# The gate's low-rank projection in one decoder layer: fp32 products in four column tiles in place of three-way split products

## The chip, the cores and the metric

One core of a Trainium2 chip runs one program: a whole layer of a hybrid decoder, for 1024 tokens of width 1024 and 256 memory tokens. The metric is the device time of one execution in microseconds (us), as the median of several runs.

## The reference, cut to what matters

```python
x = x + 0.5 * swiglu(rmsnorm(x, ffn1_norm), w_gate1, w_up1, w_down1)
h = rmsnorm(x, mix_norm)
sq, sk, sv, gq, gk, gv, gg, glr, mq = split(h @ w_in)        # glr has 16 columns, the others 128 to 512
log_a = log_sigmoid(glr @ w_gate_up + b_gate) / 16           # the forget gate of the linear attention (gla)
...
x = x + concat(swa(sq, sk, sv), gla(gq, gk, gv, gg, log_a), mem_attention(mq, mem)) @ w_out
x = x + 0.5 * swiglu(rmsnorm(x, ffn2_norm), w_gate2, w_up2, w_down2)
```

The change touches glr, the 16 low-rank columns of the combined projection, and the product with `w_gate_up` (16 x 128) behind it.

## The kernel before, in words

The program has four stages in a row: the first FFN (to about 655 us), the projection (to about 850), the mixing of the three attention groups (to about 980), and the second FFN. Activations lie with the feature on the partitions: `xT` is x transposed, eight contraction tiles k of 128 features by 1024 tokens, in fp32. Wide products take an operand apart into a high and a low part (`hT_hi`, `hT_lo`, `p_hi`, `p_lo`, type fp32r) and add three products, which is `split_product`: hi by hi on line 56, then lines 57 and 58. ScalarE makes the high part, VectorE (or GpSimd) the low one.

The projection's weights come in 19 units of 128 columns, in the order of the list `PROJ`: v, gv0, gv1, then glr as unit 3, gk as unit 4, gq as unit 5, and so on. Each unit goes through one of three slots: SyncE loads it into `p_raw` (line 1211), ScalarE writes `p_hi` (`unit_scalar`, line 1230) and VectorE writes `p_lo` (`unit_vector`, line 1240; GpSimd does units 0 to 2). The unit of glr holds its 16 columns and 112 of the next part, whose results are not used.

The order of the work is written out by hand. `groups` lists the products: eight groups of v (one for each 128 tokens, index 0 to 7), then glr for the two halves of 512 tokens (index 8 and 9), gk (10 and 11), gq, and so on. TensorE (`proj_tensor`), ScalarE (`proj_scalar`) and VectorE (`proj_vector`) each walk this list. Four PSUM banks are used in turn, so group i waits until group i - 3 or an earlier one has been taken (`proj_taken`). `prefetch` says at which group ScalarE and VectorE prepare a unit: unit u goes to the last group that used its slot, which for units 3, 4 and 5 is group 7, the last of v; ScalarE begins there when that group's products are done (`proj_ready`). A product of glr is scaled by the token's 1/rms (`rstd`) into `glu` by VectorE (line 1534). Two groups later TensorE multiplies it by `gate_up_w` (line 1423), and VectorE and ScalarE make `log_a` of that.

`p_ready` counts units that are prepared. TensorE waits on it before a group (unit u wants u + 1), and SyncE waits on it before it loads unit u into its slot (u - 2).

At the program's start SyncE issues the loads of x and of the first FFN weights, then the small constants (`consts`, line 2195), `gate_up_w` among them, then the further FFN weights.

Of the kernel before, what the change touches and what calls it, by code (L numbers as in the profile page):

```python
# [9 lines left out]
F32 = mybir.dt.float32  # L10
# [6 lines left out]
P = 128  # L17
D = 1024
T = 1024
KT = D // P  # L20
# [13 lines left out]
ROW = 3 * P  # L34
GLA_HEADS = 4
GLA_DK, GLA_DV, GLA_RANK, GLA_TAU = 32, 64, 16, 16.0
LEVELS = 8
SPLITS = LEVELS - 1
MASKED = -1e30
# [21 lines left out]
def build(nc, x_in, mem_in, w_gate1, w_up1, w_down1, w_proj, w_mem, w_out, w_gate2, w_up2, w_down2, gains_in,  # L61
# [3 lines left out]
    with ctx:  # L65
# [18 lines left out]
        gate_bias = sb("gate_bias", [P, P])  # L84
        head_of = sb("head_of", [P, GLA_HEADS])
        diag_of = sb("diag_of", [P, NB, GLA_HEADS])
        gate_up_w = sb("gate_up_w", [GLA_RANK, P])
        masks = sb("masks", [P, SPLITS, HEAD], U8)
        rstd_tok = sb("rstd_tok", [P, KT + 2])

# [23 lines left out]
        for f, order in enumerate((PARTS, PARTS[4::-1] + PARTS[5:])):  # L114
            for c, r in enumerate(order):
# [33 lines left out]
            144 * KB, ("kT", [P, T], F32), ("mkT", [P, 2, MEM], F32), ("mv", [P, 2, 2 * P], F32),  # L149
            ("vg", [P, NB, 3 * P], F32), ("gqk", [P, 2, T], F32), ("log_a", [P, NB, P], F32), ("ggT", [P, 2, T], F32))  # L150
        p_hi, p_lo = place(120 * KB, ("p_hi", [P, 3, D], F32R), ("p_lo", [P, 3, D], F32R))
        p_raw = place(184 * KB, ("p_raw", [P, 3, D], F32))[0]
        (PT1, spans, Pg1, A_T0, A_T1, decays, edges, k_hat_tok, state, span_end, chunk_decay, row_max, shift, sink_shift,
         sink_exp, row_sum, row_inv) = place(
# [48 lines left out]
        x_landed = [sem(f"x_landed{i}") for i in range(8)]  # L203
        consts = [(mem_gain[:], mem_gain_in), (head_gains[:], head_gains_in),
                  (sinks[:], sinks_in.rearrange("(a n) -> a n", a=1).to_broadcast([P, SWA_HEADS])),
                  (gate_bias[:], gate_bias_in.rearrange("n a -> a n").to_broadcast([P, P])), (gate_up_w[:], gate_up_in),
                  (ident[:], ident_in), (head_ones_raw[:], head_ones_in)]
        NCONST = len(consts)
        h_hi_ready = sem("h_hi_ready")
# [1007 lines left out]
        def unit_scalar(act, u):  # L1217
# [11 lines left out]
            wait(act, proj_ready, unit_free(u))  # L1229
            nc.scalar.activation(p_hi[:, s, :], p_raw[:, s, :], ACT.Copy).then_inc(p_hi_ready, 1)  # L1230

        def unit_vector(dve, u, engine=None):
            s = u % 3
            dve.wait_ge(p_hi_ready, u + 1)
            if u == NPROJ:
                dve.wait_ge(k_gated, NB)
                dve.wait_ge(edge_ready, NB)
            if NPROJ < u < NPROJ + 3:
                dve.wait_ge(o_ready, NB)
            (engine or nc.vector).tensor_tensor(p_lo[:, s, :], p_raw[:, s, :], p_hi[:, s, :].bitcast(F32),  # L1240
                                    ALU.subtract).then_inc(p_ready, 1)
# [106 lines left out]
        def delayed(i):  # L1348
# [7 lines left out]
                return ("norm", normed.index((n, h)))  # L1356
            return None

        def proj_tensor(pe):
            for i, (n, h) in enumerate(groups):  # L1360
                us = units_of(n)
                for u in us:
                    pe.wait_ge(p_ready, u + 1)
                if i < 4:
                    pe.wait_ge(down_added, x_final(0, i, 1))
                wait(pe, proj_taken, i - 3)
                if i == NG - 2:
                    pe.wait_ge(diag_taken, 1)
                if i == NG - 1:
                    spans_of(pe, 0)  # L1370
                    pe.wait_ge(proj_taken, NG - 2)
                    pe.wait_ge(head_normed, len(normed))
                    scores(pe, 0, 0)
                    scores(pe, 1, 0)
                if n in ("mv", "mk0", "mk1"):
                    pe.wait_ge(mem_split, 2)
                for k in range(KT):
                    kc = slice(k * P, (k + 1) * P)
                    if n == "v":
                        pe.wait_ge(h_ready, split_count(1, k, h // 4))  # L1380
                        tok = slice(h * P, (h + 1) * P)

                        mm = split_product(nc, ps[:, i % 4, 0:3 * P], hT_hi[:, k, tok], hT_lo[:, k, tok],
                                           p_hi[:, 0:3, kc], p_lo[:, 0:3, kc], k == 0, k == KT - 1)
                    elif n == "mv":
                        tok = slice(h * P, (h + 1) * P)
                        mm = split_product(nc, ps[:, i % 4, 0:2 * P], memT_hi[:, k, tok], memT_lo[:, k, tok],
                                           p_hi[:, 0:2, kc], p_lo[:, 0:2, kc], k == 0, k == KT - 1)
                    elif n in ("mk0", "mk1"):
                        s = us[0] % 3  # L1390
                        mm = split_product(nc, ps[:, i % 4, 0:MEM], p_hi[:, s, kc], p_lo[:, s, kc],
                                           memT_hi[:, k, :], memT_lo[:, k, :], k == 0, k == KT - 1)
                    else:
                        s = us[0] % 3
                        cols = slice(h * HALF, (h + 1) * HALF)
                        mm = split_product(nc, ps[:, proj_bank(i), :], p_hi[:, s, kc], p_lo[:, s, kc],
                                           hT_hi[:, k, cols], hT_lo[:, k, cols], k == 0, k == KT - 1)
                mm.then_inc(proj_ready, 1)
                if i == 1:

                    pe.wait_ge(sumsq_added, sumsq_count(1))
                    pe.wait_ge(down_added, Base(1).evict)
                    for t in range(NB):
                        mm = nc.tensor.matmul(ps[:, 5, t:t + 1], rstd[:, t * P:(t + 1) * P], ones[:, 0:1],
                                              start=True, stop=True)
                    mm.then_inc(tok_summed, 1)
                    norm_sum(pe, 1)
                if i == NB - 1:

                    pe.wait_ge(mem_split, MEM_FOLDED)  # L1410
                    pe.wait_ge(mem_normed, 1)
                    for t in range(2):
                        nc.tensor.matmul(ps[:, 5, KT + t:KT + t + 1], memT[:, 0, t * P:(t + 1) * P], ones[:, 0:1],
                                         start=True, stop=True)
                    nc.tensor.matmul(ps[:, 4, 0:MEM], ones[:, :], memT[:, 0, :], start=True, stop=True
                                     ).then_inc(mem_summed, 1)
                small = delayed(i)
                if small and small[0] == "gate":
                    g = small[1]
                    pe.wait_ge(proj_taken, gi[("glr", g)] + 1)  # L1420
                    pe.wait_ge(mem_normed, 3)
                    for t in range(4):
                        mm = nc.tensor.matmul(ps[:, 4 + g, t * P:(t + 1) * P], glu[0:GLA_RANK, g, t * P:(t + 1) * P],
                                              gate_up_w[:, :], start=True, stop=True)
                    mm.then_inc(gate_ready, 1)
                elif small:
                    j = small[1]
                    if j < 2:
                        pe.wait_ge(gate_summed, 2)
                    head_sum(pe, j, width(j))  # L1430
                if i == gi[("k", 1)]:
                    pe.wait_ge(gains_scaled, 4)
                    pe.wait_ge(pool_product, 1)
                    for t in range(NB):
                        mm = nc.tensor.matmul(ps[:, 6, t * GLA_HEADS:(t + 1) * GLA_HEADS], ggT[:, 0, blk(t)], head_of[:, :],
                                              start=True, stop=True)
                    mm.then_inc(diag_summed, 1)
# [61 lines left out]
        def proj_vector(dve):  # L1499
# [4 lines left out]
            for i, (n, h) in enumerate(groups):  # L1504
# [6 lines left out]
                    dve.wait_ge(mem_normed, 3)  # L1511
                for u in prefetch.get(i, []):
                    unit_vector(dve, u)
                if i == NG - 1:
                    dve.wait_ge(bias_landed, 16)
                    bias_max(dve, 0, 0)
                    bias_max(dve, 1, 0)
                    gate_edges(dve, 0)
                    denominators(dve, 0, 0)
# [11 lines left out]
                    ins = nc.vector.scalar_tensor_tensor(out=gqk[:, 0, cols], in0=bank, scalar=float(GLA_DK) ** -0.5,  # L1531
                                                         in1=rstd[:, cols], op0=ALU.mult, op1=ALU.mult)
                elif n == "glr":
                    ins = nc.vector.tensor_tensor(glu[0:GLA_RANK, h, :], bank[0:GLA_RANK, :],
                                                  rstd[0:GLA_RANK, cols], ALU.mult)
                else:
                    at = {"gk": lambda: gqk[:, 1, cols], "k": lambda: kT[:, cols],
                          "g": lambda: ggT[:, int(n[2]), cols], "m": lambda: mqT[:, int(n[2]), cols],
# [24 lines left out]


        prefetch = {}
        for u in range(3, NPROJ):
            prefetch.setdefault(last_group[u - 3] - 1, []).append(u)


# [616 lines left out]
        def _(sp):  # L2186
# [4 lines left out]
            for q in ("21", "12", "22"):  # L2191
                for x in range(2):
                    load_w(sp, 0, x, q, 0)
            for dst, src in consts:
                sp.dma_start(dst, src).then_inc(const_landed, 16)
            ffn_sync(sp, 0)
# [35 lines left out]
        def _(pool):  # L2232
            nc.gpsimd.memset(eps[:], EPS).then_inc(const_set, 1)
            nc.gpsimd.memset(ones[:], 1.0).then_inc(const_set, 1)
            nc.gpsimd.memset(rel_bias[:], MASKED).then_inc(const_set, 1)
            pool.wait_ge(bias_row_ready, 1)
            pool.dma_start(bias_dram.rearrange("(h p u) -> h p u", h=SWA_HEADS, p=P),
                           bias_row[:].unsqueeze(1).to_broadcast([SWA_HEADS, P, ROW])).then_inc(bias_stored, 16)
# [221 lines left out]
```

## Time and profile before

| | us |
|---|---|
| median of 3 runs | 1708.91 |
| lowest and highest | 1707.11, 1709.62 |
| the profiled execution, its own time | 1708.84 |
| its span in the trace | 1707.0 |
| TensorE (PE) busy in the span | 1687.6 |

The span is the trace's time from the first instruction to the last; the execution's own time is 1.84 us longer. PE is TensorE's matmuls, PEld its weight loads, DVE is VectorE, ACT ScalarE, POOL GpSimd, SP SyncE. A matmul's record begins when it starts and ends, by a model, when its last column is out, so records of neighbouring matmuls overlap and their distance from start to start is what each costs. An fp32 matmul leaves two records, an fp32r one leaves one. In the shapes of a record, 128\*32 means 128 rows by 32 columns of the array.

### The profile page before, as it was taken

To read this page: it belongs to the slowest core of one execution; us is meant where nothing else is said; L and a number is where in the kernel's file an instruction comes from. 1 tells how busy PE (TensorE), PEld (TensorE's weight loads), DVE (VectorE), ACT (ScalarE), POOL (GpSimd) and SP (SyncE) were. 2 spreads that over 40 slices of the span, in tenths; PEclk is the share of its full clock that TensorE was granted. 3 is DMA by queue.
4 is the path that set the end of the run, shared out by engine and by line. 5 is a ranking of instruction groups with operands and counts; after the bars stand their busy time and mean duration, and the time that the engine had idled before them with its cause. 6 is when DMAs were issued, how large, how long until landed. Compare 5 with 4: busy or idle time off the path is not lost.

```text
span 1707.0 us, 24818 instructions
## 1 busy us (share of the span) xinstructions
PE 1687.6 (99%) x8287; PEld 1379.9 (81%) x8287; DVE 1122.2 (66%) x1575; ACT 726.3 (43%) x1367; POOL 551.2 (32%) x451
## 2 busy tenths in 40 slices
PE   9999999999999999999989999999999999999999
PEld 6788888888888889888756688888888888888887
DVE  7975555555499597348888864985555555569654
ACT  5533333333344464233368722443333333344442
POOL 0454445544130133012157512155544444310000
PEclk9999999999999999999999999999999999999999
DMA  7342232233774532120100122222233322584434
GB/s 207 71 149 99 92 104 92 98 108 119 265 248 142 160 99 75 62 74 26 37 2 2 50 88 101 73 99 93 104 110 118 114 95 92 176 286 155 133 109 165
DMA packets 101693, 191.69 MB, mean 112 GB/s; under 512 B 11491, under 2 KB 13972, under 8 KB 101612
## 3 DMA queue, kind: packets, MB, share of 16 engines
q1 hardware_dynamic: 100528, 188.48, 32.8%
q0 software_dynamic: 848, 2.10, 0.9%
q8 instruction: 47, 0.77, 0.2%
q14 instruction: 34, 0.28, 0.1%
q10 hardware_dynamic: 236, 0.06, 0.0%
HBM read 139.74 MB, written 50.86 MB: 112 GB/s over the span
## 4 chain that ended last, share of the span: by engine, by line
PE 92%; DVE 3%; ACT 1%; POOL 1%; issue 1%; DVEq 0%; ACTq 0%
PE ps L56 29%; PE ps L58 29%; PE ps L57 29%; PE ps L1701 1%; PE ps L1629 1%; ACT glu L1834 1%; POOL Pg L2001 1%; DVE loT L376 1%; PE ps L1619 1%; PE ps L1750 0%; DVE ring L505 0%; PE ps L1738 0%; PE ps L1724 0%; DVE qg L1908 0%; DVE A_T L1924 0%
## 5 line engine op out<-in xcount | busy, mean ns | idle before, releaser
L505 DVE TENSOR_TENSOR ring<-w_raw,ring 128x512 fp32r<-128x512 f32 x240 | 238.3, 1008 | 218.7 <-ACT ring L500 218.4
L56 PE MATMUL ps<-hiT,ring 128*128 128x512 f32 x672 | 261.5, 389 | 1.5 <-DVE ring L505 1.5
L58 PE MATMUL ps<-hiT,ring 128*128 128x512 f32 x672 | 261.4, 389 | 0.0
L57 PE MATMUL ps<-loT,ring 128*128 128x512 f32 x640 | 249.0, 389 | 0.0
L56 PE MATMUL ps<-down_ring 128*128 128x512 f32 x616 | 239.6, 389 | 0.0
L57 PE MATMUL ps<-down_ring 128*128 128x512 f32 x616 | 239.6, 389 | 0.0
L58 PE MATMUL ps<-down_ring 128*128 128x512 f32 x616 | 239.6, 389 | 0.0
L56 PE MATMUL ps<-hiB,ring 128*128 128x512 f32 x576 | 224.9, 390 | 0.0
L58 PE MATMUL ps<-hiB,ring 128*128 128x512 f32 x576 | 224.1, 389 | 0.0
L500 ACT ACTIVATE ring<-w_raw 128x512 fp32r<-128x512 f32 x240 | 150.4, 628 | 165.0 <-PE ps L58 162.0
L879 ACT ACTIVATE down_ring<-down_raw 128x512 fp32r<-128x512 f32 x176 | 108.9, 629 | 225.6 <-DMA down_raw<-act_dram 183.7
L883 DVE TENSOR_TENSOR down_ring<-down_raw,down_ring 128x512 fp32r<-128x512 f32 x176 | 124.8, 718 | 111.3 <-ACT down_ring L879 111.1
L521 POOL TENSOR_TENSOR w_raw<-w_raw 128x512 f32<-128x512 f32 x40 | 58.3, 1461 | 299.3 <-DVE ring L505 283.9
L57 PE MATMUL ps<-loB,ring 128*128 128x512 f32 x384 | 149.4, 389 | 0.0
L56 PEld LDWEIGHTS ps<-hiT,ring 128*128 128x128 f32 x672 | 126.1, 188 | 28.1 <-DVE ring L505 1.9
L58 PEld LDWEIGHTS ps<-hiT,ring 128*128 128x128 f32 x672 | 126.1, 188 | 26.3
L57 PEld LDWEIGHTS ps<-loT,ring 128*128 128x128 f32 x640 | 120.1, 188 | 24.9
L56 PEld LDWEIGHTS ps<-down_ring 128*128 128x128 f32 x616 | 115.6, 188 | 24.1
L57 PEld LDWEIGHTS ps<-down_ring 128*128 128x128 f32 x616 | 115.6, 188 | 24.0
L58 PEld LDWEIGHTS ps<-down_ring 128*128 128x128 f32 x616 | 115.6, 188 | 23.9
L56 PE MATMUL ps<-hT_hi,p_hi 128*128 128x512 f32 x320 | 126.1, 394 | 1.6 <-DVE p_lo L1240 1.6
L56 PEld LDWEIGHTS ps<-hiB,ring 128*128 128x128 f32 x576 | 108.1, 188 | 22.8 <-issue 0.5
(270 smaller groups left out, 3023.3 us busy)
## 6 DMA issues: line engine op xcount, KB each, us to landing
down_raw<-act_dram SPq DMA_DIRECT2D x154, 256.0 KB, 2.7
w_raw<-in_w_gate SPq DMA_DIRECT2D x88, 256.0 KB, 3.0
w_raw<-in_w_up SPq DMA_DIRECT2D x88, 256.0 KB, 3.2
act_dram<-actT SPq DMA_DIRECT2D x88, 256.0 KB, 2.0
act_dram<-act SPq DMA_DIRECT2D x66, 256.0 KB, 2.0
wd<-in_w_down SPq DMA_DIRECT2D x44, 256.0 KB, 4.8
wd_mirrored<-in_w_down SPq DMA_DIRECT2D x33, 256.0 KB, 4.4
p_raw<-in_w_proj SPq DMA_DIRECT2D x15, 512.0 KB, 3.6
```

The costliest lines, as they stand in the source:

```text
L56: nc.tensor.matmul(out, w_hi, x_hi, start=first, stop=False, skip_group_check=resumed)
L57: nc.tensor.matmul(out, w_hi, x_lo, start=False, stop=False, skip_group_check=resumed)
L58: return nc.tensor.matmul(out, w_lo, x_hi, start=False, stop=last, skip_group_check=resumed)
L376: nc.vector.tensor_tensor(part_lo_of(f, r, j), part_source(f, r, j), part_hi_of(f, r, j).bitcast(F32), ALU.subtract).then_inc(part_ready, 1)
L500: nc.scalar.activation(ring[:, e % RING, 0, :], op_source(e), ACT.Copy).then_inc(op_hi, 1)
L505: nc.vector.tensor_tensor(ring[:, e % RING, 1, :], op_source(e), ring[:, e % RING, 0, :].bitcast(F32), ALU.subtract).then_inc(op_ready, 1)
L521: nc.gpsimd.tensor_tensor(w_of(x, "11"), w_of(x, "11"), w_of(x, "21"), ALU.subtract).then_inc(w_summed, 1)
L879: nc.scalar.activation(down_ring[:, down_slot(k), 0, :], down_source(f, k), ACT.Copy).then_inc(op_hi, 1)
L883: nc.vector.tensor_tensor(down_ring[:, down_slot(k), 1, :], down_source(f, k), down_ring[:, down_slot(k), 0, :].bitcast(F32), ALU.subtract ...
L1619: mm = nc.tensor.matmul(ps[:, score_bank(u, n) + g, at], qT[r, 2 * u + jj, blk(n)], kT[r, keys], start=True, stop=True)
L1629: mm = nc.tensor.matmul(ps[:, SPAN_BANK + c, :], log_a[:, n, :], spans[:, 4 * c:4 * c + 4, :], start=True, stop=True)
L1701: tr = nc.tensor.transpose(ps[:, TURN_BANK[u] + kt, i * P:(i + 1) * P], P_of[u][:, i, kt * P:(kt + 1) * P], ident[:, :])
```

## The change

- The unit of glr is no longer split into a high and a low part. Instead VectorE multiplies 32 of its 128 columns by the norm's gain into an fp32 tile `w_rank` (`rank_weights`, one instruction over 128 x 256 elements), inside its pass over group 4. That instruction counts as the unit's `p_ready`. It waits for the load of unit 3 and for nothing else.
- For glr TensorE multiplies `w_rank` by `xT`, both in fp32 (`rank_products`): for each half of the tokens 8 matmuls of 32 output columns by 512 tokens. Contraction tiles 2g and 2g + 1 add up in the partitions 32g to 32g + 31 of the bank, so that four partial sums lie side by side on 128 partitions.
- The four partial sums are added by the product behind: `gate_up_w` becomes 128 x 128, with the 16 rows repeated at the partitions 0, 32, 64 and 96 and zeros between, and line 1423's matmuls contract over 128 partitions instead of 16. VectorE's `glu` instruction covers 128 partitions instead of 16.
- `gate_up_w` is cleared by GpSimd at the start, SyncE waits for that before the constants, and loads it with four DMAs instead of one.

```diff
+RANK_ROWS = 32
-        gate_up_w = sb("gate_up_w", [GLA_RANK, P])
+        gate_up_w = sb("gate_up_w", [P, P])
+        w_rank = place(176 * KB, ("w_rank", [P, KT, RANK_ROWS], F32))[0]
...
-                  (gate_bias[:], gate_bias_in.rearrange("n a -> a n").to_broadcast([P, P])), (gate_up_w[:], gate_up_in),
+                  (gate_bias[:], gate_bias_in.rearrange("n a -> a n").to_broadcast([P, P])),
+                  *[(gate_up_w[g:g + GLA_RANK, :], gate_up_in) for g in range(0, P, RANK_ROWS)],
...
+        RANK_UNIT = PROJ.index("glr")
+        RANK_AT = 4
+        def rank_weights(dve):
+            s = RANK_UNIT % 3
+            dve.wait_ge(p_landed[s], 16 * (RANK_UNIT // 3 + 1))
+            nc.vector.tensor_tensor(w_rank[:], p_raw[:, s, :].rearrange("p (k c) -> p k c", c=P)[:, :, 0:RANK_ROWS],
+                                    gains[:, 1, :].unsqueeze(2).to_broadcast([P, KT, RANK_ROWS]), ALU.mult
+                                    ).then_inc(p_ready, 1)
...
-            dve.wait_ge(p_hi_ready, u + 1)
+            dve.wait_ge(p_hi_ready, u + 1 - (u > RANK_UNIT))
...
+        def rank_products(i, h):
+            for kk in range(2):
+                for g in range(P // RANK_ROWS):
+                    k = 2 * g + kk
+                    mm = nc.tensor.matmul(ps[g * RANK_ROWS:(g + 1) * RANK_ROWS, proj_bank(i), :], w_rank[:, k, :],
+                                          part(xT, k, h), start=kk == 0, stop=kk == 1)
+            return mm
...
-                for k in range(KT):
+                if n == "glr":
+                    mm = rank_products(i, h)
+                for k in range(0 if n == "glr" else KT):
...
-                        mm = nc.tensor.matmul(ps[:, 4 + g, t * P:(t + 1) * P], glu[0:GLA_RANK, g, t * P:(t + 1) * P],
+                        mm = nc.tensor.matmul(ps[:, 4 + g, t * P:(t + 1) * P], glu[:, g, t * P:(t + 1) * P],
...
+                if i == RANK_AT:
+                    rank_weights(dve)
...
-                    ins = nc.vector.tensor_tensor(glu[0:GLA_RANK, h, :], bank[0:GLA_RANK, :],
-                                                  rstd[0:GLA_RANK, cols], ALU.mult)
+                    ins = nc.vector.tensor_tensor(glu[:, h, :], bank, rstd[:, cols], ALU.mult)
...
-        for u in range(3, NPROJ):
+        for u in range(RANK_UNIT + 1, NPROJ):
...
+            sp.wait_ge(const_set, 4)
...
+            nc.gpsimd.memset(gate_up_w[:], 0.0).then_inc(const_set, 1)
```

On TensorE, at the end of the groups of v (lines 56 to 58 over 384 columns), there stood before the small sums over the memory tokens (1413 and 1415) and then the first split product of glr:

```order
L58 MATMUL ps<-p_hi,hT_lo 128x384
L1413 MATMUL ps<-ones,memT 128x1 x2
L1415 MATMUL ps<-memT,ones 128x256
L56 MATMUL ps<-hT_hi,p_hi 128x512
L57 MATMUL ps<-hT_lo,p_hi 128x512
L58 MATMUL ps<-hT_hi,p_lo 128x512
```

Now there stand, after the same sums, the 16 products of `rank_products`, and then the first split product of gk (all lines are numbered one higher or more):

```order
L59 MATMUL ps<-p_hi,hT_lo 128x384
L1438 MATMUL ps<-ones,memT 128x1 x2
L1440 MATMUL ps<-memT,ones 128x256
L1378 MATMUL ps<-xT,w_rank 32x512 x16
L57 MATMUL ps<-hT_hi,p_hi 128x512
L58 MATMUL ps<-hT_lo,p_hi 128x512
L59 MATMUL ps<-hT_hi,p_lo 128x512
```

The 48 split products of glr are gone, and the 16 new ones take their place; nothing else in TensorE's row changes its place.

On VectorE, from the groups of v (`vg`) over the low parts of the next units (`p_lo`) to the two takings of glr (`glu`), there stood before:

```order
L1524 TENSOR_SCALAR vg<-ps,rstd_tok 128x384 x3
L1125 RECIPROCAL rstd<-ps 128x512 x2
L1524 TENSOR_SCALAR vg<-ps,rstd_tok 128x384 x4
L1240 TENSOR_TENSOR p_lo<-p_raw,p_hi 128x1024 x3
L1524 TENSOR_SCALAR vg<-ps,rstd_tok 128x384
L1509 RECIPROCAL rstd_tok<-ps 128x2
L1510 RECIPROCAL memT<-ps 128x256
L1534 TENSOR_TENSOR glu<-ps,rstd 16x512
L1240 TENSOR_TENSOR p_lo<-p_raw,p_hi 128x1024
L1534 TENSOR_TENSOR glu<-ps,rstd 16x512
```

Now the same stretch reads:

```order
L1551 TENSOR_SCALAR vg<-ps,rstd_tok 128x384 x3
L1128 RECIPROCAL rstd<-ps 128x512 x2
L1551 TENSOR_SCALAR vg<-ps,rstd_tok 128x384
L1242 TENSOR_TENSOR w_rank<-p_raw,gains 128x256
L1551 TENSOR_SCALAR vg<-ps,rstd_tok 128x384 x3
L1254 TENSOR_TENSOR p_lo<-p_raw,p_hi 128x1024 x2
L1551 TENSOR_SCALAR vg<-ps,rstd_tok 128x384
L1534 RECIPROCAL rstd_tok<-ps 128x2
L1535 RECIPROCAL memT<-ps 128x256
L1561 TENSOR_TENSOR glu<-ps,rstd 128x512
L1254 TENSOR_TENSOR p_lo<-p_raw,p_hi 128x1024
L1561 TENSOR_TENSOR glu<-ps,rstd 128x512
```

One of the three low parts is gone from behind the groups of v, and the new weights stand after the fourth taking of v. On ScalarE the three `p_hi` of that place become two.

## Rows read from the trace of the kernel before

**Rows 1.** The page: engine totals, and the chain that ended last, by engine.

```profile
PE 1687.6 (99%) x8287; PEld 1379.9 (81%) x8287; DVE 1122.2 (66%) x1575; ACT 726.3 (43%) x1367; POOL 551.2 (32%) x451
PE 92%; DVE 3%; ACT 1%; POOL 1%; issue 1%; DVEq 0%; ACTq 0%
```

**Rows 2.** The view by windows, around glr: length, each engine's busy time, then granted clock.

```profile
694.40:707.20 12.80, 11.21 (x50) 9.11 (x49) 6.43 (x7) 2.88 (x5) 0.00 (x0) 1.00 0.36 123
```

**Rows 3.** Waits of PE from 640 to 850: total us, times, longest.

```profile
PE ps L56 <- DVE p_lo L1240: 1.6, 1, 1.6
```

**Rows 4.** Timeline around glr: start, us, engine, line, operation, [idle before].

```profile
693.85 2.95 ACT L1230 ACTIVATE p_hi<-p_raw 128x1024 fp32r<-128x1024 f32 x3 [22.34 <-PE ps L58]
693.95 0.68 PE L1415 MATMUL ps<-memT,ones 128*128 128x256 f32 x2
694.93 3.50 DVE L1240 TENSOR_TENSOR p_lo<-p_raw,p_hi 128x1024 fp32r<-128x1024 f32 x3 [4.69 <-ACT p_hi L1230]
696.21 0.50 PE L56 MATMUL ps<-hT_hi,p_hi 128*128 128x512 f32 x1 [1.59 <-DVE p_lo L1240]
696.32 0.19 PEld L57 LDWEIGHTS ps<-hT_lo,p_hi 128*128 128x128 f32 x1
...
698.95 1.74 DVE L1510 RECIPROCAL memT<-ps 128x256 f32<-128x256 f32 x1
...
707.25 0.39 PE L56 MATMUL ps<-hT_hi,p_hi 128*128 128x512 f32 x1
```

**Rows 5.** Timeline near 14 us, and the same line's durations: fp32 over 512 columns.

```profile
14.21 7.13 PE L2359 MATMUL ps<-squares,ones 128*128 128x512 f32 x16 [0.56 <-ACT squares L2263]
...
L2359 PE MATMUL ps<-squares,ones x32: 592/592/967, 5.5 to 20.8; 128*128 128x512 f32 x32
```

**Rows 6.** Timeline in the mixing: four matmuls side by side in column tiles (L1714).

```profile
865.76 1.13 PE L1619 MATMUL ps<-kT,qT 64*128 64x256 f32 x8 [0.39 <-ACT decays L1802]
866.83 0.32 PE L1714 MATMUL ps<-vg,k_hat_tok 128*32 128x64 f32 x8
867.08 0.44 PE L1701 MATMUL ps<-ident,rstd 128*128 128x128 f32 x2
...
866.83 0.16 PEld L1714 LDWEIGHTS ps<-vg,k_hat_tok 128*32 128x32 f32 x8 [0.33 <-issue]
```

**Rows 7.** L1714's records in flight at 866.87, 866.90 and 866.92.

```profile
L1714 PE MATMUL ps<-vg,k_hat_tok x4: 243/243/243, 866.8 to 866.8; 128*32 128x64 f32 x4
...
L1714 PE MATMUL ps<-vg,k_hat_tok x5: 219/243/243, 866.8 to 866.9; 128*32 128x64 f32 x5
...
L1714 PE MATMUL ps<-vg,k_hat_tok x8: 219/231/243, 866.8 to 866.9; 128*32 128x64 f32 x8
```

**Rows 8.** Timeline: two matmuls (four records) side by side in tiles of 64 columns.

```profile
868.10 0.65 PE L1738 MATMUL ps<-glu,vg 128*64 128x256 f32 x4
```

**Rows 9.** VectorE at groups 3 and 4 of v; and a group of 128 x 256.

```profile
680.30 0.62 DVE L1524 TENSOR_SCALAR vg<-ps,rstd_tok 128x384 f32<-128x384 f32 x1
681.31 0.62 DVE L1524 TENSOR_SCALAR vg<-ps,rstd_tok 128x384 f32<-128x384 f32 x1 [0.39 <-PE ps L58]
...
L1529 DVE TENSOR_TENSOR mkT<-ps,memT 128x256 f32<-128x256 f32 x2 | 0.8, 419 | 0.0
```

**Rows 10.** SyncE's load of unit 3 with the two next ones.

```profile
649.91 1.80 SPq L1211 DMA_DIRECT2D p_raw<-in_w_proj  x3
```

**Rows 11.** The chain of waits: the gate's product, and fp32 transposes of 128 x 128.

```profile
712.85 1.08 PE ps L1423 x8
...
875.50 1.11 PE ps L1701 x8
```

**Rows 12.** Timeline of the start: constants, the load behind them, its reader, GpSimd.

```profile
13.85 0.52 SPq L2195 DMA_DIRECT2D gate_up_w<-in_gate_up  x1
15.36 0.43 SPq L468 DMA_DIRECT2D w_raw<-in_w_gate  x1
...
49.58 0.61 ACT L500 ACTIVATE ring<-w_raw 128x512 fp32r<-128x512 f32 x1
...
0.93 0.10 POOL L2235 MEMSET rel_bias<- 33x8 f32 x1
```

## The prediction, made before the changed kernel ran

> **What bounds the kernel now.** I read the page first: TensorE is busy for 99% of the span, and the chain that ended last runs over it for 92% [rows 1]. So a microsecond less of TensorE's own work should be a microsecond of the time, if nothing else is late at that place. The place is glr, between the groups of v and gk. The waits of TensorE from 640 to 850 us have one line only: 1.6 us in front of a split product, released by VectorE's `p_lo` [rows 3]. The windows say the same of glr's stretch: in 12.8 us TensorE is busy 11.21, VectorE 6.43, ScalarE 2.88, and the granted clock is 1.00, the 2.4 GHz level [rows 2]. The timeline shows how the wait comes about [rows 4]: ScalarE begins the three high parts (units 3, 4, 5) at 693.85, when the last group of v is done, VectorE begins the low parts at 694.93, and the first product of glr can start at 696.21, after 1.59 us of idle TensorE. The first product of gk starts at 707.25. Between these two lie glr's 48 split products, so one costs (707.25 - 696.21) / 48 = 0.230 us.
>
> What I have to find is when gk will start. Everything behind gk is released by work before it, not by a time of its own, so I expect the rest to move by what gk moves.
>
> **Removed.** 48 split products, 11.04 us, and the wait of 1.59 us in front of them, which belongs to unit 3's high and low part. The small sums over the memory tokens end at 693.95 + 0.68 = 694.63 [rows 4]. One high part on ScalarE and one low part on VectorE go as well (3.50 / 3, about 1.2 us, for the latter); they mattered only through the wait.
>
> **Added on TensorE.** 16 fp32 matmuls over 512 columns, 32 records. Price of one record: line 2359 has 16 records in 7.13 us, the last of them 0.592 long, so (7.13 - 0.592) / 15 = 0.436 us from start to start [rows 5]; an fp32 matmul over 512 columns costs 0.872. One after another the 16 would take 13.95 us, more than the 11.04 that they replace. So the change lives on how many of them run at once.
>
> The trace has one line with just this form, line 1714: four fp32 matmuls in 128 x 32 tiles, each into other partitions of one bank, with different weights and different moving data, but with 64 columns. Its eight records take 0.32 us in all [rows 6]. In turn they would start 0.436 x 64 / 512 = 0.0545 apart, and the last would start after 0.38. In fact four records are in flight by 866.87, the fifth begins by 866.90, and all eight run in the window from 866.92 [rows 7]: the first record of each of the four tiles starts at once, then the second of each. I call that a round. Two tiles of 64 columns side by side do the same with 256 columns: four records in 0.65 us [rows 8], where two rounds of 0.218 and the end of the last one would make that, and four in turn would not.
>
> `rank_products` gives eight rounds: two halves, two contraction tiles for each column group, two records. At the full rate that is 8 x 0.436 = 3.49 us. From 866.83 to the fifth record's 866.90 to 866.91 is about 0.08 us where 64 columns need 0.0545, so a round at 64 columns costs 0.025 more than its streaming. I add it as a fixed cost of a round (8 x 0.025 = 0.20), since it comes in between columns, and not as a factor of 1.47. Bounds: 0 and the factor, which would make 5.13.
>
> The tile shape changes twice. Line 1714 starts 0.06 us before the modelled end of the line ahead (865.76 + 1.13 = 866.89) [rows 6]; so glr starts at about 694.63 - 0.06 = 694.57. Behind it the next line starts at 867.08, 0.16 after the last records' 866.92, of which 0.0545 are streaming: 0.1 us for leaving. Then gk can start at 694.57 + 3.49 + 0.20 + 0.10 = 698.36.
>
> **What else must be there in time.** (a) `w_rank`: VectorE makes it between the takings at 680.30 (0.62 long) and 681.31, in front of which it idles 0.39 us now. The nearest instruction, 128 x 256 out of two operands, takes 0.419 [rows 9]; with strided reading it may be double, and then the taking at 681.31 comes 0.4 us later, which TensorE wants only for group 8, after 694. The wait in front of it is for unit 3's load, issued from 649.91 on [rows 10]; queued behind it are only the takings of v. It is ready 13 us before TensorE wants it. (b) Unit 4's low part, for gk: it is now the first in the row, so it is done where unit 3's was, and gk could start at 696.21. The products of glr, until 698.36, hide it; that cover is 2.1 us, and where glr took less than 1.6 us, this wait would be the next. (c) `glu`: VectorE has unit 5's low part, a taking of v and the reciprocals ahead of it; the last of these ended at 700.69 [rows 4], now one low part (1.2 us) earlier, and the gate's product comes only after the first group of gk, near 703.8. (d) Unit 6's load waits for the fourth `p_ready`, which now comes with `w_rank`, at 681 instead of 696: earlier, so no loss.
>
> **Edits at no cost.** The gate's product contracts over 128 rows: eight records with 16 rows take 1.08 us, eight fp32 records with 128 rows 1.11 [rows 11], so 0.03 twice at most. `glu` over 128 partitions has the same 512 elements in each. At the start SyncE issues three more constants, 0.52 us each [rows 12], so the FFN loads behind them come 1.6 us later; the first was issued at 15.36 and its reader runs at 49.58, which hides it. The new wait for GpSimd's clearing stands at 10 us in SyncE's queue, and GpSimd's earlier clearings are over at about 1 us.
>
> **The sum.** gk starts at 698.36 instead of 707.25: 8.89 us less. Against the profiled execution's 1708.84 (span 1707.0, and 0.07 from the median of 1708.91) that is **1699.9 us**.
>
> **A rule against the row.** While a matmul runs here the next one's weights load: line 57's load starts at 696.32, inside the matmul that began at 696.21 for 0.50, and both use all rows [rows 4]. The Trainium skill ("TensorE: Matmul & The Clock Gate", Part 3, The mechanism) says that a weight load overlaps with matmuls in flight only when its row group differs; the four tiles here share one row group, so by it the loads would stand between the rounds. By the row they don't, and the row decides for me. With line 1714's eight loads in 0.16 us [rows 6], 32 loads would add 0.64 us, and the time would be 1700.3.
>
> **Rivals.**
> 1. *The rounds stretch.* Four tiles read four streams of 512 fp32 columns, and the 0.08 against 0.0545 us of line 1714 is a factor, not a fixed cost. Then glr takes 5.13, gk starts at 699.80, 7.45 us earlier: 1701.4. For it: no row has four streams of more than 64 columns. Against it: two streams of 256 columns run at full rate [rows 8]. The Trainium skill ("TensorE: Matmul & The Clock Gate", Part 3, Measured speedup vs the span model) gives 2.38 times for three column tiles with 512 columns, not 3; no run here shows that case.
> 2. *Two at a time.* Matmuls start in the order of the program, and a tile's second record has to wait for its first; if that holds up the next tile's, only two records run together: 16 x 0.436 = 6.98, gk at 701.65, 5.6 us earlier: 1703.2. Against it: four records in flight at 866.87 [rows 7].
> 3. *One at a time, slower than before.* Place: the 32 records of glr, if with 512 columns one tile's record keeps out the next. Price: 32 x 0.436 = 13.95, gk at 708.6, 1.4 us later: 1710.2; with the loads of 0.19 us each [rows 4] bare between them 6.1 more, 1716.3. The point from which it decides is a record's cost above (707.25 - 694.67) / 32 = 0.39 us. The same two groups of rows speak against it.
> 4. *The gain is taken back.* Something behind gk keeps its old time, in the mixing or the second FFN, where VectorE, GpSimd and DMAs end waits of TensorE: 1703 to 1709 by how much is kept. Against it: all that I found in the code is released by counts of earlier work, and before 850 TensorE has no other wait [rows 3].
>
> **How the numbers follow.** Forecast 0.72, rival 1 0.12, rival 2 0.05, rival 3 0.05 (0.02 of it above 1712.3), rival 4 0.06 (two thirds of it above 1705.5). A difference of 0.2%, 3.4 us, is about what a measurement of this kernel can tell from no change; below 1705.5 is faster. Faster: 0.72 + 0.12 + 0.05 + 0.02 = 0.91. Slower: 0.02. Same: 0.07. The range: at the low end no cost of a round and no change of shape (0.3 us), and the spread of the runs below the median, 1.8 us, of which I take 1.5: 1698.1. At the high end rival 1 with the same spread: 1702.9. That leaves out rivals 2 to 4, 0.16.
>
> **What would show it.** In the timeline after: 32 records of 128\*32 begin near 694.6 with no wait on `p_lo` in front, and gk's first product starts near 698.4, against 699.8 by rival 1 and 701 to 715 by rivals 2 and 3. From start to start of a round 0.44 to 0.46 us is my forecast, 0.64 rival 1. The waits of TensorE up to 850 lose their 1.6 us. In the mixing and the second FFN the same lines lie 8.9 us earlier. The prediction is wrong if glr takes more than 5 us, or if the shift at 850 is not the shift at the end.

## The result, and the profile after

The changed kernel takes 1699.34 us (median of 5 runs, 1699.17 to 1699.60), the kernel before in the runs beside it 1708.76 (1706.86 to 1709.62). The ratio is 0.9946 with a 95% interval of 0.9935 to 0.9957. 1699.9 was forecast, with 1698.1 to 1702.9 as the range. The profiled execution took 1699.35 with a span of 1697.6, 9.4 us less than the span before.

The page's totals of the changed kernel, which answer to [rows 1]:

```profile
PE 1679.9 (99%) x8271; PEld 1372.0 (81%) x8271; DVE 1121.5 (66%) x1575; ACT 725.3 (43%) x1366; POOL 554.3 (33%) x452
PE 92%; DVE 3%; ACT 1%; POOL 1%; issue 1%; DVEq 0%; ACTq 0%
```

TensorE is 7.7 us shorter busy and still holds 92% of the chain; 48 records are gone and 32 have come (8287 to 8271).

The timeline around glr in the changed kernel (start, us, engine, line, operation), which answers to [rows 4]:

```profile
694.00 0.50 PE L1438 MATMUL ps<-ones,memT 128*128 128x1 f32 x4
694.36 0.68 PE L1440 MATMUL ps<-memT,ones 128*128 128x256 f32 x2
694.97 3.64 PE L1378 MATMUL ps<-xT,w_rank 128*32 128x512 f32 x32
698.54 0.50 PE L57 MATMUL ps<-hT_hi,p_hi 128*128 128x512 f32 x1
...
681.24 0.41 DVE L1242 TENSOR_TENSOR w_rank<-p_raw,gains 128x256 f32<-128x256 f32 x1
```

The idle place in front of glr is gone: the 32 records begin where the small sums end, and gk follows 3.57 us later. `w_rank` is ready 13 us ahead. From the small sums' first start to gk's first it was 13.66 us before (693.59 to 707.25; the first number is line 1413's start in that trace) and is 4.54 now, 9.12 us less.

Inside glr the records in flight at 695.30, and the weight loads (PEld; in brackets the idle time before them, where `issue` means that no wait shows):

```profile
L1378 PE MATMUL ps<-xT,w_rank x4: 617/617/617, 695.0 to 695.0; 128*32 128x512 f32 x4
...
694.97 0.16 PEld L1378 LDWEIGHTS ps<-xT,w_rank 128*32 128x32 f32 x8 [0.33 <-issue]
695.42 0.13 PEld L1378 LDWEIGHTS ps<-xT,w_rank 128*32 128x32 f32 x4 [0.30 <-issue]
695.85 0.13 PEld L1378 LDWEIGHTS ps<-xT,w_rank 128*32 128x32 f32 x4 [0.30 <-issue]
```

Four records run at a time, and every 0.43 us four weights are loaded for a later round, while a round is running. From round to round it takes (3.64 - 0.592) / 7 = 0.435 us, where 0.592 is the length of the last record [rows 5].

TensorE's waits from 640 to 850 us, which answer to [rows 3]:

```profile
PE ps L1714 <- DVE qg L1934: 1.5, 1, 1.5
```

The wait on `p_lo` is gone. The one that shows now is the first wait of the mixing, which stood just behind 850 before and has moved into the window. The mixing's and the second FFN's waits are the same as before to 0.1 us.

### The profile page after: what moved, and what is told of

Read it like the earlier page. It is cut to its first block, busy times and chain, and to the rows that moved or that the text cites. A ratio compares the mean times of both kernels' runs of the same rounds, so it can differ in the third digit from the quotient of the medians.

```text
span 1697.6 us, 24788 instructions
## 1 busy us (share of the span) xinstructions
PE 1679.9 (99%) x8271; PEld 1372.0 (81%) x8271; DVE 1121.5 (66%) x1575; ACT 725.3 (43%) x1366; POOL 554.3 (33%) x452
## 4 chain that ended last, share of the span: by engine, by line
PE 92%; DVE 3%; ACT 1%; POOL 1%; issue 1%; DVEq 0%; ACTq 0%
PE ps L57 29%; PE ps L59 29%; PE ps L58 29%; PE ps L1727 1%; PE ps L1655 1%; PE ps L1645 1%; POOL Pg L2027 1%; DVE loT L379 1%; ACT glu L1860 0%; PE ps L1776 0%; DVE ring L508 0%; PE ps L1764 0%; PE ps L1750 0%; DVE qg L1934 0%; DVE A_T L1950 0%
## 5 line engine op out<-in xcount | busy, mean ns | idle before, releaser
L57 PEld LDWEIGHTS ps<-hiB,ring 128*128 128x128 f32 x576 | 108.1, 188 | 22.8 <-issue 0.5
L59 PEld LDWEIGHTS ps<-hiB,ring 128*128 128x128 f32 x576 | 108.1, 188 | 22.6
```

The costliest lines, as they stand in the source:

```text
L57: nc.tensor.matmul(out, w_hi, x_hi, start=first, stop=False, skip_group_check=resumed)
L59: return nc.tensor.matmul(out, w_lo, x_hi, start=False, stop=last, skip_group_check=resumed)
```

## The experiments

My theory after the result: the 9.4 us are three parts. The wait in front of glr, glr's products at four tiles at a time, and something not in the prediction, about 0.7 us between gk and the next group, where the gate's products stand. The runs take each part alone.

### One column tile instead of four

The changed kernel with all 16 products into one column tile:

```diff
-            for kk in range(2):
-                for g in range(P // RANK_ROWS):
-                    k = 2 * g + kk
-                    mm = nc.tensor.matmul(ps[g * RANK_ROWS:(g + 1) * RANK_ROWS, proj_bank(i), :], w_rank[:, k, :],
-                                          part(xT, k, h), start=kk == 0, stop=kk == 1)
+            for k in range(KT):
+                mm = nc.tensor.matmul(ps[0:RANK_ROWS, proj_bank(i), :], w_rank[:, k, :], part(xT, k, h),
+                                      start=k == 0, stop=k == KT - 1)
```

> The changed kernel, but all 16 fp32 products of glr go to the same 32 partitions (one column tile, eight contraction tiles added up in it); only the first 16 rows of gate_up_w are filled. Theory A (the gain of the products comes from four tiles running at once): records in turn, 0.43 to 0.436 us each, so glr takes 32 x 0.436 = 13.95 us instead of 3.57, gk starts 10.4 us later than in the changed kernel, time about 1709.7, no longer faster than before. Rival (it comes from having fewer products and no wait, and one tile would do as well): within 1 us of the changed kernel, 1699 to 1700.

Measured: 1709.65 us (1707.54 to 1710.07), ratio to before 1.0001, interval 0.9991 to 1.001. Its timeline around glr:

```profile
694.72 13.92 PE L1376 MATMUL ps<-xT,w_rank 128*32 128x512 f32 x32
...
708.57 0.50 PE L57 MATMUL ps<-hT_hi,p_hi 128*128 128x512 f32 x1
```

In turn the records cost 13.85 us from the first one's start to gk's, (13.92 - 0.592) / 31 = 0.430 each. The gain over before is gone, although the wait is not there. Theory A holds to 0.1 us, and the rival falls: in one tile the same products cost 10.3 us more than in four, and also more than the 11.04 us of the split products that they replace.

### Tile after tile

The changed kernel with the two loops exchanged:

```diff
-            for kk in range(2):
-                for g in range(P // RANK_ROWS):
+            for g in range(P // RANK_ROWS):
+                for kk in range(2):
```

> The changed kernel with the two loops of rank_products exchanged: both contraction tiles of a column group, then the next column group. Same 16 products. Theory A1 (a record starts in the order of the program, and one that must wait for its own tile holds up those behind it): the four records of a tile run in turn, the next tile's first starts with the fourth, so 13 steps of 0.436 us in a half and 12 more in the second, 10.9 us against 3.57, time about 1706.7. Theory A2 (the engine takes a free tile's record past a waiting one): 3.5 to 3.6 us as in the changed kernel, time 1699.3. Something between, near 7 us and 1702.8, would mean that only two records get past each other.

Measured: 1698.88 us (4 runs, 1696.95 to 1699.49), as the changed kernel. Its timeline:

```profile
694.13 3.68 PE L1378 MATMUL ps<-xT,w_rank 128*32 128x512 f32 x32
697.74 0.50 PE L57 MATMUL ps<-hT_hi,p_hi 128*128 128x512 f32 x1
...
L1378 PE MATMUL ps<-xT,w_rank x4: 617/617/617, 694.1 to 694.2; 128*32 128x512 f32 x4
```

gk follows 3.61 us after the first record, against 3.57; the last row shows four records in flight at 694.46. So a record that waits for its own tile does not hold up another tile's (theory A1 and rival 2 of the prediction), even where the program writes a tile's two products in a row. Whether the engine picks them or they are put in that order on the way to it, the trace doesn't tell.

### The gate's product over 128 rows, and over 64

The kernel before with the gate's product alone changed (`glu` and `gate_up_w` have 128 partitions, as in the changed kernel, but rows 16 to 127 of `gate_up_w` are zero):

```diff
-                        mm = nc.tensor.matmul(ps[:, 4 + g, t * P:(t + 1) * P], glu[0:GLA_RANK, g, t * P:(t + 1) * P],
+                        mm = nc.tensor.matmul(ps[:, 4 + g, t * P:(t + 1) * P], glu[:, g, t * P:(t + 1) * P],
```

> The kernel before with the gate's product alone over 128 rows: gate_up_w 128 x 128 with zeros below its 16 rows, glu over 128 partitions; glr stays a split product. In the changed kernel a gate product takes 1.03 us from the last split product's start to the next one's, before 1.40. Theory A (16 rows are another shape of the array, and the change of shape costs that): 1.03 here too, twice 0.37, so 0.7 us less than before, about 1708.0. Rival (it is because glu is ready earlier, or glr's own form): 1.40 as before, and the time of before. By the prediction's own step 0.03 us more each. The times alone may not tell 0.7 us; the starts in the timeline do.

and the same with `glu[0:64]` and `gate_up_w[0:64]`:

> The kernel before with the gate's product over 64 rows (48 of them zeros): again a shape of the array that is not 128 x 128. From the last split product's start to the next one's: theory A (a change of the array's shape costs 0.37 us there and back): 1.40 us as with 16 rows. Rival (it is the 16 rows, or the number of rows): between 1.03 and 1.40, about 1.2. The time itself, 1707 to 1709, tells nothing.

Measured: 1706.24 us over 128 rows (11 runs, ratio 0.9987, 0.9978 to 0.9996) and 1709.33 over 64 (one run). The first gate product in its surroundings, in the timelines of before, of the two runs and of the changed kernel:

```profile
712.46 0.39 PE L58 MATMUL ps<-hT_hi,p_lo 128*128 128x512 f32 x1
712.78 1.15 PE L1423 MATMUL ps<-gate_up_w,glu 16*128 16x128 f32 x8
713.86 0.50 PE L56 MATMUL ps<-hT_hi,p_hi 128*128 128x512 f32 x1
```

```profile
712.34 0.39 PE L58 MATMUL ps<-hT_hi,p_lo 128*128 128x512 f32 x1
712.57 1.05 PE L1423 MATMUL ps<-gate_up_w,glu 128*128 128x128 f32 x8
713.38 0.48 PE L56 MATMUL ps<-hT_hi,p_hi 128*128 128x512 f32 x1
```

```profile
713.00 0.39 PE L59 MATMUL ps<-hT_hi,p_lo 128*128 128x512 f32 x1
713.32 1.16 PE L1424 MATMUL ps<-gate_up_w,glu 64*128 64x128 f32 x8
714.41 0.50 PE L57 MATMUL ps<-hT_hi,p_hi 128*128 128x512 f32 x1
```

```profile
703.93 0.39 PE L59 MATMUL ps<-hT_hi,p_lo 128*128 128x512 f32 x1
704.16 1.05 PE L1448 MATMUL ps<-gate_up_w,glu 128*128 128x128 f32 x8
704.96 0.48 PE L57 MATMUL ps<-hT_hi,p_hi 128*128 128x512 f32 x1
```

From the last split product's start to the next one's: 1.40, 1.04, 1.41 and 1.03 us. It goes with 128 rows and not with glr or with how early `glu` is, and 64 rows cost as much as 16. The weight loads, first of before and then of the run over 128 rows, show where the 0.37 us stand:

```profile
712.78 0.96 PEld L1423 LDWEIGHTS ps<-gate_up_w,glu 16*128 16x128 f32 x8 [0.35 <-issue]
713.86 0.19 PEld L56 LDWEIGHTS ps<-hT_hi,p_hi 128*128 128x128 f32 x1
```

```profile
712.35 1.08 PEld L1423 LDWEIGHTS ps<-gate_up_w,glu 128*128 128x128 f32 x8
713.35 0.19 PEld L56 LDWEIGHTS ps<-hT_hi,p_hi 128*128 128x128 f32 x1
```

Over 128 rows the gate's first weights load at 712.35, while the split product before it runs, and its first product starts at 712.57. Over 16 rows they load only at 712.78, together with the first product, and the next split product's load comes late in the same way, at 713.86 against 713.35. The median gate record is no longer, 270 ns over 16 rows and 275 over 128. So it is the change of the array's shape, 0.37 us there and back, and the gate's two products gave 0.74 us of the gain. The time of the first run fell by 2.6 us, more than 0.74 and more than was expected; the part on the clock says what the rest is.

### The wait alone

The kernel before, with unit 3's high and low part in buffers of their own (`hi_of` and `lo_of` give them for unit 3) and made at group 4 of v; the split products of glr and the gate over 16 rows stay:

```diff
+        g_hi, g_lo = place(176 * KB, ("g_hi", [P, 1, D], F32R), ("g_lo", [P, 1, D], F32R))
...
-            wait(act, proj_ready, unit_free(u))
+            if u != EARLY:
+                wait(act, proj_ready, unit_free(u))
...
-            prefetch.setdefault(last_group[u - 3] - 1, []).append(u)
+            prefetch.setdefault(EARLY_AT if u == EARLY else last_group[u - 3] - 1, []).append(u)
```

> The kernel before with the wait in front of glr alone taken away: unit 3's high and low part go into buffers of their own (176 and 180 KB) and are made at group 4 of v; the 48 split products and the gate over 16 rows stay. Theory A (the wait is worth what it lasts, nothing else is late there): glr starts at 694.5 instead of 696.2, gk 1.6 to 1.8 us earlier, time about 1707.1. Rival (VectorE, with the same work placed otherwise, or the low part of the next unit is late next): the gain is under 0.5 us or turns up as a wait in front of gk.

Measured: 1706.99 us (11 runs, 1705.49 to 1708.23), ratio 0.9988, interval 0.9979 to 0.9997. Its timeline:

```profile
694.41 0.50 PE L1423 MATMUL ps<-ones,memT 128*128 128x1 f32 x4
694.78 0.68 PE L1425 MATMUL ps<-memT,ones 128*128 128x256 f32 x2
695.11 0.58 PE L56 MATMUL ps<-hT_hi,g_hi 128*128 128x512 f32 x1
...
706.22 0.39 PE L56 MATMUL ps<-hT_hi,p_hi 128*128 128x512 f32 x1
```

From the small sums' start to gk's it is 11.81 us, 1.85 less than before's 13.66. The page's 1.59 us of idle is counted from the modelled end of the last record; with that record's tail, which a following product overlaps, the wait was worth 1.85. No new wait shows up to 850 us. The rival falls.

### The removed work kept

The changed kernel, with unit 3's high and low part still made at group 7 of v though nobody reads them; glr waits for a semaphore that `w_rank` sets:

```diff
-        for u in range(RANK_UNIT + 1, NPROJ):
+        for u in range(RANK_UNIT, NPROJ):
...
-                    pe.wait_ge(p_ready, u + 1)
+                    if n == "glr":
+                        pe.wait_ge(rank_ready, 1)
+                    else:
+                        pe.wait_ge(p_ready, u + 1)
```

> The changed kernel, but unit 3's high and low part are still made, by ScalarE and VectorE at group 7 of v, ahead of units 4 and 5, and nobody reads them; the products of glr wait for w_rank alone, by a semaphore of its own. Theory A (the removed work was worth only the wait that it caused): the low part of unit 4 ends 1.2 us later, at about 698.0, just under gk's start at 698.5, so the time stays within 0.3 us of the changed kernel's 1699.3 (a wait in front of gk of at most 0.3). Rival (VectorE's or ScalarE's time is worth something of itself in this stretch): 1.0 to 1.2 us slower, 1700.4.

Measured: 1699.03 us (4 runs, 1696.96 to 1699.39), as the changed kernel. Its three low parts on VectorE:

```profile
694.69 3.50 DVE L1255 TENSOR_TENSOR p_lo<-p_raw,p_hi 128x1024 fp32r<-128x1024 f32 x3 [4.69 <-ACT p_hi L1234]
```

They run from 694.69 to 698.19, so the second, gk's, ends near 697.0; gk starts at 697.88, 3.57 us after glr's first record, with no wait. About 1.2 us of VectorE's time and 1.0 of ScalarE's were worth nothing by themselves in this stretch. The rival falls.

### The place where the clock falls

The run over 128 rows, 1706.24 us where about 1708.0 was expected, was 1.9 us faster than its part explains, and the single times of one kernel lie in two groups: 1698.8 to 1699.6 and 1696.8 to 1697.0 for the changed kernel and the two variants that keep its time. The granted clock of TensorE in windows of 3 us (length, busy times of PE, PEld, DVE, ACT and POOL, then the clock and two numbers on DMAs), first in the changed kernel, then in the run of before with the gate over 128 rows:

```profile
850.00:853.00 3.00, 2.77 (x9) 1.67 (x10) 2.83 (x7) 0.66 (x3) 0.01 (x1) 0.54 0.00 0
853.00:856.00 3.00, 3.00 (x17) 1.55 (x15) 1.82 (x12) 1.05 (x3) 1.05 (x3) 0.89 0.02 5
```

```profile
859.00:862.00 3.00, 3.00 (x16) 1.48 (x13) 2.86 (x8) 0.35 (x3) 0.00 (x0) 1.00 0.00 0
862.00:865.00 3.00, 2.30 (x28) 1.36 (x25) 1.56 (x11) 3.00 (x11) 1.63 (x4) 1.00 0.00 0
```

The kernel before shows 0.59 and 0.84 there. A clock of 0.54 is a mixture of the two levels, 2.4 and 1.2 GHz. In these two profiles the fall lies 3 to 9 us behind the place where TensorE waits 1.5 us for VectorE at the start of the mixing (not 10 to 20, as the expectation below has it). So I filled that place with six fp32 matmuls whose result nobody reads, into a bank that the next products overwrite:

```diff
                     pe.wait_ge(proj_taken, NG)
+                    for _ in range(FILL):
+                        nc.tensor.matmul(ps[:, O_BANK, 0:P], ones[:, :], ones[:, :], start=True, stop=True)
                     pe.wait_ge(biased, 8)
```

> The changed kernel with six fp32 matmuls of ones by ones (128 columns, about 1.3 us), whose result nobody reads, where TensorE waits 1.5 us for VectorE at the start of the mixing. Times of one kernel so far lie in two groups some 1.7 us apart, and the profiles with the longer one show the granted clock at its lower level for some 3 to 7 us in the stretch 10 to 20 us after that place (before, changed), that with the shorter one (gate over 128 rows) does not. Theory A (the clock falls because TensorE stood idle there): with the place filled the clock stays at 1.00 in nearly all runs, time about 1697.5. Rival (it has another cause, such as the small matmuls that follow): as the changed kernel, 1699.3, or slower by up to 0.3 if the fill delays the products behind it.

Measured: 1696.66 us (5 runs: 1696.46, 1696.56, 1696.66, 1697.59, 1699.03), ratio to before 0.9931, 0.9918 to 0.9945. The profiled execution is the slowest of the five, 1699.03, and the clock did not fall in it: its second FFN begins early (the first sum of squares of the second norm starts at 1040.9, against 1042.7 in the changed kernel), but there TensorE waits for VectorE, which the changed kernel's profile does not show:

```profile
PE ps L57 <- DVE down_ring L886: 0.9, 2, 0.7
```

So a held clock is not the whole of a run's time. Then the changed kernel, it with the fill, and the kernel before with the fill on one chip:

> The changed kernel as it is, on the chip of the two below. Theory A (its times lie in two groups by whether the clock falls at the start of the mixing): median near 1699.3 with single runs near 1697.0.

> The changed kernel with the fill, beside the changed kernel. Theory A: the median 1696.5 to 1697, most runs there, 2 to 3 us less than the changed kernel on the same chip; rival (the five runs of the first try were luck): as the changed kernel within 0.5.

> The kernel before with the same fill. Theory A (the fall of the clock has nothing to do with the change under study): it gains as much as the changed kernel does, median 1706 to 1707, and its distance to the changed kernel with the fill is the sum of the change's parts, 1.85 + 7.27 + 0.74 = 9.9 us. Rival (part of the 9.4 us came from a different clock): a distance under 9 us.

Measured: the changed kernel 1699.42 (four runs 1699.32 to 1699.43, one 1696.76); with the fill 1696.83 (1696.59 to 1698.24), ratio to before 0.9931, interval 0.9918 to 0.9945; before with the fill 1707.50 (11 runs, 1706.65 to 1708.94), ratio 0.9993, 0.9984 to 1.0002. Timeline and windows of the changed kernel with the fill:

```profile
844.54 1.13 PE L1700 MATMUL ps<-mkT,mqT 64*128 64x256 f32 x8
845.60 1.60 PE L1789 MATMUL ps<-ones 128*128 128x128 f32 x12
847.14 1.79 PE L1716 MATMUL ps<-qg,kg_first 32*128 32x64 f32 x56
...
849.00:852.00 3.00, 2.44 (x14) 1.45 (x14) 2.83 (x6) 1.51 (x7) 0.85 (x3) 1.00 0.02 5
852.00:855.00 3.00, 2.65 (x20) 1.46 (x20) 2.59 (x13) 1.84 (x6) 0.25 (x1) 1.00 0.00 0
```

With the place filled the clock stays at its upper level, and 2.6 us go in the median. The mean clock of all ten runs of the changed kernel with the fill is 1.000; of the 18 runs without it, the two variants counted, it is 0.998 or 0.999. The three shorter ones among these 18, near 1697.0, read 0.999 like the profiled execution of 1699.35, so the two groups of times are not simply runs with and without the fall; none of the shorter ones was profiled, and what sets them apart stays open. So does why the run over 128 rows, with the same wait of 1.5 us, kept a clock of 1.000 in seven of its eleven runs. Of all versions the changed kernel with the fill is the fastest, 1696.8 us.

The fill is worth the same to both kernels up to the second FFN: the first sum of squares of the second norm starts at 1052.2 us before, 1050.0 with the fill, 1042.7 in the changed kernel and 1040.6 with the fill, 2.2 and 2.1 us. About half of that shows as a wait of TensorE for VectorE's `hT_lo`, 1.1 us, which the profiles of before and of the changed kernel show and none with the fill does. In the median before gains only 1.1 from the fill, less than expected (1706 to 1707); its interval takes in no gain, and its profile has 0.6 us more of a wait in the second FFN (on ScalarE's `G`). Its two slowest runs, 1708.11 and 1708.94, read a mean clock of 0.999, the other nine 1.000; what spreads those from 1706.65 to 1707.84 stays open. The two kernels with the fill lie 10.7 us apart in the medians and 10.1 in the profiles' spans (1705.7 and 1695.6), where theory A had 9.9; up to the second FFN they lie 9.4 us apart with the fill and 9.5 without. So no part of the change's gain came from this fall of the clock.

## Why the prediction was right, step by step

- *The bound.* Right: what glr lost, the end lost. At gk the changed kernel is 8.71 us ahead (707.25 to 698.54) and at the end 9.4; rival 4, a gain taken back, did not come.
- *The wait in front of glr.* Right in kind, mis-sized: 1.59 us of idle from the view of waits, 1.85 by the run that took it away alone. The sum had it right all the same, since it counted from glr's start: 694.57 was forecast, 694.56 came (694.97, less the 0.41 by which that trace is later at the small sums).
- *The products.* Right: eight rounds, four records each. What remains of the 9.12 us is 9.12 - 1.85 = 7.27, a difference and not a run of its own. Rival 3 is refuted for four tiles by the timeline, and its price is confirmed by the run with one tile: 13.85 us where 13.95 was worked out.
- *The cost of a round.* Wrong in size: 0.025 us on top of the streaming, taken from rounds of 64 columns, is not there in every round with 512, at most once (the loads stand 0.45 us apart at first and then 0.43); a round takes 0.435, the price of one fp32 record. Glr takes 3.57 us, not 3.79. Rival 1's factor is not there either: 0.64 was its round. The 2.38 of 3 for column tiles (the Trainium skill, "TensorE: Matmul & The Clock Gate", Part 3, Measured speedup vs the span model) is not what four tiles do here: 13.85 / 3.57 = 3.9 of 4.
- *The weight loads.* The row was right: the loads of one row group stand every 0.43 us inside the rounds, and the rounds are no longer than a record's price. The bullet by which a load overlaps only where its row group differs (the Trainium skill, "TensorE: Matmul & The Clock Gate", Part 3, The mechanism) does not hold here; the same section also names loads into a background weight buffer as pulled ahead, which the prediction passed over; no run here shows which buffer a load takes. By the prediction's own terms, 0.64 us of loads would have made 1700.6, not 1700.3; nothing else hangs on it.
- *The covers.* Right: `w_rank` early, unit 4's low part ready about 2.0 us before gk starts (695.35 and 1.2, against 698.54) and 0.9 with the old work kept, `glu` in time, the constants' 1.6 us (the FFN load behind them is issued at 16.92 instead of 15.36) without a trace at their reader.
- *The gate's product.* The step that failed. I priced 16 rows against 128 by the length of eight records, 1.08 and 1.11 us [rows 11], and got 0.06 us of loss. The right measure is from the product before to the product behind: 1.40 against 1.03. I had weighed the change of shape for glr (0.1 us on leaving) and not seen that each of the gate's two old products made such a change on entering and on leaving. That is 0.74 us of gain.

The sum by the measured parts: 1.85 + 7.27 + 0.74 = 9.86 us, less the 0.41 by which this execution stands late at the small sums (its first split product, at 21.23 instead of 20.78, is late already), makes 9.45. Of the other profiles that of the loops exchanged reaches the small sums 0.43 us earlier than before and that of the wait alone 0.82 later, so this is the spread of the start, not the change's. That the forecast, 8.89 us, came within 0.6 of the 9.49 between the two profiled executions (1708.84 and 1699.35) is in part luck: the late start hid 0.41 us of what the rounds (0.22) and the gate (0.74, with 0.06 of loss allowed for) gave beyond it.

## What to carry to other kernels

Price a matmul between others by the distance from the start of the one before it to the start of the one behind, never by its own records: that shows what entering and leaving another array shape costs. Here a product with 16 output columns was worth doing in full fp32 with four tiles side by side on the partitions (3.57 us against 11.04 of split products) and not in one tile (13.85); two side by side were not run. The sum over the four cost nothing, since a following contraction took it in. The preparing step that VectorE and ScalarE had to finish before TensorE went on was worth its wait and nothing more: the run that kept the work and dropped only the dependency was as fast.

## What I had not expected of the hardware

Four 128 x 32 tiles with different weights and different moving data ran at the full rate, 3.9 times one tile, in either order of the program. Going from split products at 128 x 128 to eight records at 16 or 64 rows and back cost 0.37 us more than 128 rows did. And one idle place of 1.5 us, in front of a stretch with many short waits, was followed, in every profile without the fill but one, by a few us of the granted clock's lower level. Kept busy there with products that nobody uses, TensorE held its upper level in all three profiles, and the median of the changed kernel was 2.6 us less. In the one profile without the fill where the clock did not fall (the gate over 128 rows) the same idle place was there, so it does not force the fall.
